# GLU of units 0 and 1 on shared weight tiles, tables stored in longer runs, and setup work moved

### What does this kernel compute?

```python
def s5_mixer(u, h0_re, h0_im, a_re, a_im, log_dt, b_re, b_im, c_re, c_im, d_skip, w_glu):
    ...                      # linear recurrence over time, 64 groups of 16 channels, 64 states each
    y = y.reshape(bsz, length, D_MODEL) + d_skip.astype(F32) * u.astype(F32)
    z = jax.nn.gelu(y).astype(u.dtype) @ w_glu          # [.., 1024] @ [1024, 2048]
    gate_in, gate = jnp.split(z, 2, axis=-1)
    out = gate_in * jax.nn.sigmoid(gate)
    return out, xr[:, -1].astype(h0_re.dtype), xi[:, -1].astype(h0_im.dtype)

x = x + y                                               # layer 0: y is the mixer's output
x = x + sqrelu_mlp(rmsnorm(x, norm_ffn[layer]), w_up[layer], w_down[layer])   # 1024 -> 4096 -> 1024
# layer 1: attention over a window of 128, then the same kind of MLP
```

### What was edited?

- GLU of unit 1 now runs among the tiles of GLU of unit 0, on the same four weight tiles, which are loaded once for both; unit 0's norm and unit 1's follow inside this work and inside unit 0's up. Unit 1 gets gate buffers of its own, and its residual rows are asked for ahead of GLU.
- The tables are stored by one DMA where there were three (W2, W3, W3s) or two (C, S), in runs of 6 and 8 KB for a partition; C and S share one tile, and so do the three W tables.
- The sample rows' small tensor HNu came by four DMAs whose runs are 32 bytes; now one DMA fetches it in 1 KB runs into HNr, asked for earlier, and a copy on ScalarE puts it in order.
- The first three weight tiles are asked for in block 5 of the loop, and no longer behind block 6.
- The sum of R0 and R02 moves from GpSimd to VectorE.
- Two casts move from the loop to behind it. Rotation work (ta, td, tst) is spread over blocks 0 to 2.

```diff
-        self.sTr = scr("sTr", [128, 16, 2, 4, 64], F32)
+        self.sTr = scr("sTr", [128, 16, 4, 2, 64], F32)
...
-        self.trC = sb("trC", [128, NG, 64], F32)
...
-        self.trS = sb("trS", [128, NG, 64], F32)
+        rotations = self.top
+        self.tr = sb("tr", [128, NG, 2, 64], F32)
...
-        self.tw = [dict(W2=sb("W2a", [128, 8, 128], BF16), W3=sb("W3a", [128, 8, 128], BF16), W3s=sb("W3sa", [128, 8, 128], BF16)) for i in range(2)]
+        self.tw = [sb("W23a", [128, 2, 3, 4, 128], BF16) for i in range(2)]
...
+        self.HNr = self.nc.alloc_sbuf_tensor_at("HNr", [128, 4, 128], BF16, offset=self.sb_base + tw2 + 4096)
...
-        P.extend([("sns",)] + [("xq", 0, r) for r in range(4)] + [("snu",)] + [("xq", 0, r) for r in range(4, 8)] + [("ml", 0, 0), ("ml", 0, 1), ("xr0", 0), ("xr0", 1)])
-        P.extend([("w1", 0, 0), ("w2", 0, 0), ("td", 0), ("w3", 0, 0), ("xn", 0, 0), ("xn", 0, 1), ("w1", 0, 1), ("w2", 0, 1), ("ml", 1, 0), ("w3", 0, 1), ("cast",), ("cast",), ("xn", 0, 2), ("sbo",), ("xn", 0, 3)])
+        P.extend([("sns",)] + [("xq", 0, r) for r in range(4)] + [("snu",)] + [("xq", 0, r) for r in range(4, 8)] + [("sbo",), ("ml", 0, 0), ("ml", 0, 1), ("xr0", 0), ("xr0", 1)])
+        P.extend([("w1", 0, 0), ("w2", 0, 0), ("td", 0), ("w3", 0, 0), ("xn", 0, 0), ("xn", 0, 1), ("w1", 0, 1), ("w2", 0, 1), ("ml", 1, 0), ("w3", 0, 1), ("cast",), ("cast",), ("xn", 0, 2), ("xn", 0, 3)])
...
-        P.extend([("sut",), ("sh0", 0), ("sh0", 1)])
+        P.extend([("sh0", 0), ("sh0", 1), ("shw", 0), ("shw", 1), ("sbp",), ("sut",), ("du", 0)])
...
-            P.extend([("sx", g)] + self.merge(self.s5_block(g), self.tables(g)) + ([("shw", 0), ("shw", 1)] if g == 0 else []) + [("sy", g)] + ([("tg", g - 1)] if g else []))
+            P.extend([("sx", g)] + self.merge(self.s5_block(g), self.tables(g)) + ([("wl", n) for n in range(self.WEIGHTS)] if g == 5 else []) + [("sy", g)] + ([("tg", g - 1)] if g else []))
...
-                P += [("xr", 0), ("sdu",), ("vt",)] + [("wl", n) for n in range(self.WEIGHTS)]
+                P += [("xr", 0), ("sdu",), ("vt",)]
...
-        P.extend([("xld", 1, 0), ("xld", 1, 1), ("sho", 0), ("sho", 1)])
-        for j in range(4):
-            heavy = glu(0)[4 * j:4 * j + 4]
-            if j == 3:
+        P.extend([("xr", 1), ("xld", 1, 0), ("xld", 1, 1), ("sho", 0), ("sho", 1), ("cast",), ("cast",)])
+        rows = self.s5_norm(1)
+        for n, (u, j) in enumerate(((0, 0), (0, 1), (1, 0), (0, 2), (1, 1), (0, 3), (1, 2), (1, 3))):
+            heavy = glu(u)[4 * j:4 * j + 4]
+            if (u, j) == (0, 3):
...
-            spread(heavy, self.s5_norm(1)[max(j - 1, 0) * 4:j * 4])
-            P.extend(([("sge",), ("sgt",), ("shs",)] if j == 0 else [("gains",)] if j == 1 else []) + [("sgl", j)])
-        P.extend(rest)
+            if (u, j) == (1, 2):
+                spread(heavy, rest[:-4])
+            elif (u, j) == (1, 3):
+                spread(heavy[:2], rest[-4:])
+                P.extend(heavy[2:])
+            else:
+                spread(heavy, rows[:3] if n else [])
+                rows = rows[3:] if n else rows
+            if u == 0:
+                P.extend(([("sge",), ("sgt",), ("shs",)] if j == 0 else [("gains",)] if j == 1 else []) + [("sgl", j)])
...
             if u == 0:
-                first = self.s5_norm(1)[12:] + first
+                first = self.merge(rows, chain(0, 1)) + first
             if u:
                 first.insert(0, ("rst", u - 1))
-            if u < 7:
+            if 0 < u < 7:
                 first += [("",)] * (8 - len(first))
                 first.insert(len(first) // 3, ("xr", u + 1))
-            else:
+            elif u == 7:
                 first += self.attend(range(0, 3), (0, 4))
...
                 spread(up(0, u), first)
-            if u < 7:
+            if u == 0:
+                second = self.merge(turns(0, 1), second[:16]) + second[16:]
+            elif u < 7:
                 spread(glu(u + 1)[:12], between)
...
-        B = [("ta", 1), ("td", 2), ("tst", 1), ("ta", 2), ("td", 3), ("tst", 2), ("ta", 3), ("tst", 3)] if g == 0 else []
-        C = [("cast",)] if g < 7 else []
+        B = ([("ta", g + 1)] + ([("td", g + 2)] if g < 2 else []) + [("tst", g + 1)]) if g < 3 else []
+        C = [("cast",)] if g < 6 else []
...
-            return [s for s in self.s5_steps(g, first, last) if s[0] not in ("tabe", "tabt", "tabw")]
+            return [s for s in self.s5_steps(g, first, last) if s[0] not in ("tabe", "tabt", "tabw") and s != ("du", 0)]
...
-                "glu": lambda u, i: [("glu", u, i // 4)], "kvq": lambda u, i: [("kvq", u, i // 4)], "o": lambda u, i: [("o", u, i // 4)]}
+                "glu": lambda u, i: [("glu", u if u > 1 else 0, i // 4)], "kvq": lambda u, i: [("kvq", u, i // 4)], "o": lambda u, i: [("o", u, i // 4)]}
...
             w.wait_ge(*S["r0_summed"].at((7, 1)))
+            w.wait_ge(*S["m_made"].at((3, 1)))
+            w.wait_ge(*S["trig_stored"].at(1))
         if t[0] == "up":
...
-        for k, key in enumerate(("W2", "W3", "W3s")):
-            e.dma_start(out=m.sWy[:, 2 * g:2 * g + 2, k], in_=tw[key][:].rearrange("p (h q) k -> p h q k", h=2)).then_inc(*S["tw_stored%d" % (g % 3)].dma(g))
+        e.dma_start(out=m.sWy[:, 2 * g:2 * g + 2], in_=tw[:]).then_inc(*S["tw_stored%d" % (g % 3)].dma(g))
...
-        gs = slice(p * 16, (p + 1) * 16)
...
-        for k, src in enumerate((m.trC, m.trS)):
-            e.dma_start(out=m.sTr[:, 4 * p:4 * p + 4, k], in_=src[:, gs].rearrange("p (b q) k -> p b q k", b=4)).then_inc(*S["trig_stored"].dma(p))
+        e.dma_start(out=m.sTr[:, 4 * p:4 * p + 4], in_=m.tr[:, p * 16:(p + 1) * 16].rearrange("p (b q) s k -> p b q s k", b=4)).then_inc(*S["trig_stored"].dma(p))
...
         elif u:
-            self.all_stored(w)
+            w.wait_ge(*S["lt_made"].at((7, 1)))
+            w.wait_ge(*S["r0_summed"].at((7, 1)))
         else:
...
-        e.activation(out=m.trC[:, gs], in_=m.trS[:, gs], func=AF.Abs).then_inc(*S["trig_made"].up())
-        e.activation(out=m.trS[:, gs], in_=m.trS[:, gs], func=AF.Sin, scale=-TWO_PI_SAFE).then_inc(*S["trig_made"].up())
+        e.activation(out=m.tr[:, gs, 0], in_=m.tr[:, gs, 1], func=AF.Abs).then_inc(*S["trig_made"].up())
+        e.activation(out=m.tr[:, gs, 1], in_=m.tr[:, gs, 1], func=AF.Sin, scale=-TWO_PI_SAFE).then_inc(*S["trig_made"].up())
...
-        e.activation(out=m.trC[:, gs], in_=m.trC[:, gs], func=AF.Sin, scale=-TWO_PI_SAFE, bias=m.quarter[:]).then_inc(*S["trig_made"].up(p))
+        e.activation(out=m.tr[:, gs, 0], in_=m.tr[:, gs, 0], func=AF.Sin, scale=-TWO_PI_SAFE, bias=m.quarter[:]).then_inc(*S["trig_made"].up(p))
...
             w.wait_ge(*S["glu_added"].at((u, 12 + r)))
+            if u == 1:
+                w.wait_ge(*S["n_turned"].at((0, 0, 3)))
         elif tag == 1:
...
+        if u == 1 and i == 0:
+            w.wait_ge(*S["y_summed"].at((7, 1)))
...
-        e.activation(out=m.sg[i % 4], in_=m.banks[b][:, 256:512], func=AF.Sigmoid).then_inc(*S["glu_gate"].up((u, i)))
+        e.activation(out=self.gate(u, i), in_=m.banks[b][:, 256:512], func=AF.Sigmoid).then_inc(*S["glu_gate"].up((u, i)))
...
         e.tensor_tensor(out=m.R02[:], in0=ins_b(m.BC[3][:, gs, :], 2, 8), in1=ins_b(m.c2R[:, gs, :], 3, 16), op=ALU.mult).then_inc(*S["r0_made"].up((g, h)))
+        w.wait_ge(*S["r0_made"].at((g, h)))
+        e.tensor_tensor(out=R0[:], in0=R0[:], in1=m.R02[:], op=ALU.add).then_inc(*S["r0_summed"].up((g, h)))
 
...
             e.tensor_tensor(out=t[:], in0=ins_b(m.BC[1][:, part, :], 2, 8), in1=ins_b(m.c2L[:, part, :], 3, 16), op=ALU.mult).then_inc(*S["lt_made"].up((g, h)))
-        w.wait_ge(*S["r0_made"].at((g, h)))
-        e.tensor_tensor(out=m.R0[h][:], in0=m.R0[h][:], in1=m.R02[:], op=ALU.add).then_inc(*S["r0_summed"].up((g, h)))
 
...
         w.wait_ge(*S["su_stored"].at("all"))
-        for t in range(4):
-            e.dma_start(out=m.HNu[:, :, t, :], in_=m.sU[:, t].rearrange("k (g c) -> k g c", c=16)).then_inc(*S["su_loaded"].dma("all"))
+        e.dma_start(out=m.HNr[:], in_=m.sU[:]).then_inc(*S["su_loaded"].dma("all"))
+
+    def act_sbp(self, e, w):
+        m, S = self.m, self.S
+        w.wait_ge(*S["su_loaded"].at("all"))
+        e.copy(out=m.HNu[:].rearrange("p g t c -> p t g c"), in_=m.HNr[:].rearrange("p t (g c) -> p t g c", c=16)).then_inc(*S["su_placed"].up("all"))
 
...
+    def gate(self, u, i):
+        return (self.m.sg1 if u == 1 else self.m.sg)[i % 4]
```

More of the change, by code:

```diff
@@ L59 @@
 for _engine, _names in (("pe", "a_turned bc_turned w1_made w2_made w3_turned"), ("act", "act_setup a_copied c_out trig_made w1_out w3_cast w3s_out"),
-                        ("dve", "dve_setup b_out trig_frac r0_made w2_out"), ("pool", "lt_made r0_summed")):
+                        ("dve", "dve_setup b_out trig_frac r0_made r0_summed w2_out"), ("pool", "lt_made")):
     for _n in _names.split():
@@ L239, in lay_out @@
```

(37 more changed lines are left out.)

### What did one profiled run look like?

The page is one execution under the profiler, slowest core; times in us unless marked ns, Lnnn a source line. Parts: engine busy times, 40 slices in busy tenths (PEclk is TensorE's granted clock), DMA queues, the critical chain, the costliest instruction groups (busy, mean ns, idle before and its releaser), DMA issues.

```text
span 3049.9 us, 48576 instructions; the slowest of 8 cores (3026.3 to 3049.9 us)
## 1 busy us (share of the span) xinstructions
PE 2774.6 (91%) x16471; PEld 1413.3 (46%) x16771; DVE 1245.3 (41%) x2170; ACT 1112.0 (36%) x2107; POOL 1054.3 (35%) x1212
## 2 busy tenths in 40 slices
PE   4675699798999899999999899999999999999998
PEld 3563345344444445444444444444444444444453
DVE  5794246434343434320243444443434344543301
ACT  5332432343325232413252552626253444524120
POOL 4452473535526363515130221304040312206140
PEclk9786899999999999999999999999999999999999
DMA  7999887789678896746544535435454545355234
GB/s 128 167 142 173 194 241 220 210 219 251 191 199 252 228 250 196 231 154 206 195 153 166 168 137 167 164 129 205 140 187 145 188 143 192 117 163 147 100 125 142
DMA packets 167213, 543.29 MB, mean 178 GB/s; under 512 B 22108, under 2 KB 89980, under 8 KB 124796
## 3 DMA queue, kind: packets, MB, share of 16 engines
q1 hardware_dynamic: 111084, 494.80, 50.7%
q0 software_dynamic: 51152, 45.09, 12.2%
q10 hardware_dynamic: 4736, 0.26, 0.1%
HBM read 535.85 MB, written 96.14 MB: 207 GB/s over the span
## 4 chain that ended last, share of the span: by engine, by line
PE 80%; DMA 6%; DVE 4%; issue 4%; POOL 3%; ACT 2%; another core or an unknown queue 1%; SPq 0%; DVEq 0%; ACTq 0%; POOLq 0%
PE bank L1380 27%; PE bank L1370 26%; PE bank L1390 7%; PE bank L1401 5%; PE bank L1411 4%; DMA W<-wup 2%; DMA trb<-sTr 2%; PE bank L1361 1%; PE bank L1439 1%; DMA xst<-xp 1%; PE bank L2324 1%; PE bank L1451 1%; PE bank L1309 1%; DMA HNu<-sU 1%
## 5 line engine op out<-in xcount | busy, mean ns | idle before, releaser
L1370 PE MATMUL bank<-XT,W 128*128 128x512 bf16 x3974 | 931.2, 384 | 55.1 <-ACT Hh L1621 12.4
L1380 PE MATMUL bank<-W,Hh 128*128 128x512 bf16 x3979 | 918.8, 381 | 7.7 <-issue 2.1
L2010 POOL TENSOR_TENSOR Hh<-Hh 128x512 bf16<-128x512 bf16 x512 | 548.8, 1076 | 718.5 <-ACT Hh L1621 717.3
L1370 PEld LDWEIGHTS bank<-XT,W 128*128 128x128 bf16 x4096 | 386.5, 99 | 493.2 <-issue 88.4
L1380 PEld LDWEIGHTS bank<-W,Hh 128*128 128x128 bf16 x4096 | 388.5, 98 | 445.2 <-issue 23.0
L1621 ACT ACTIVATE Hh<-bank 128x512 bf16<-128x512 f32 x512 | 305.6, 597 | 624.7 <-PE bank L1370 622.2
L1882 DVE TENSOR_TENSOR scf<-bank,bias 128x512 f32<-128x512 f32 x248 | 160.3, 685 | 357.7 <-PE bank L1439 354.9
L1681 ACT ACTIVATE exb<-scf 128x512 bf16<-128x512 f32 x248 | 151.0, 625 | 234.1 <-DVE scf L1882 171.0
L1390 PE MATMUL bank<-W,XTg 128*128 128x512 bf16 x1003 | 225.9, 385 | 7.8 <-DMA W<-wglu 3.3
L1932 POOL TENSOR_SCALAR rstd<-ssq 128x1 f32<-128x1 f32 x96 | 25.4, 265 | 512.4 <-ACT HNt L1604 507.3
L1390 PEld LDWEIGHTS bank<-W,XTg 128*128 128x128 bf16 x1024 | 100.8, 99 | 131.4 <-issue 15.2
(11 more groups left out here) (372 smaller groups left out, 3012.8 us busy)
## 6 DMA issues: line engine op xcount, KB each, us to landing
W<-wup SPq DMA_DIRECT2D x128, 1024.0 KB, 7.2
W<-wdn SPq DMA_DIRECT2D x128, 1024.0 KB, 5.1
W<-wglu SPq DMA_DIRECT2D x32, 1024.0 KB, 6.8
W<-wkvq SPq DMA_DIRECT2D x24, 1024.0 KB, 5.3
wyb<-sWy SPq DMA_DIRECT2D x48, 384.0 KB, 8.7
wup<-w_up POOLq DMA_DIRECT2D x16, 1024.0 KB, 54.9
wdn<-w_down POOLq DMA_DIRECT2D x16, 1024.0 KB, 68.0
R<-xp SPq DMA_DIRECT2D x8, 2048.0 KB, 18.4
```

The lines of the kernel that those rows point to most:

```text
L1370: ins = e.matmul(m.banks[b][:, 0:512], lhsT=W[:, kt, (ft % 4) * 128:(ft % 4 + 1) * 128], rhs=m.XT[:, kt, :], start=(kt == 0), stop=(kt == 7))
L1380: ins = e.matmul(m.banks[b][:, 0:512], lhsT=m.Hh[:, ft, r * 128:(r + 1) * 128], rhs=W[:, f, :], start=(ft == 0), stop=(ft == 31))
L2010: e.tensor_tensor(out=m.Hh[:, ft, :], in0=m.Hh[:, ft, :], in1=m.Hh[:, ft, :], op=ALU.mult).then_inc(*S["squared"].up((l, u, ft)))
```

### How fast was the old version?

| | us |
|---|---|
| three runs | 3419.43, 3504.39, 3056.51 |
| median | 3419.43 |
| the profiled execution, its own time | 3051.48 |
| its span on the slowest core | 3049.9 |
| spans of the eight cores | 3026.3 to 3049.9 |
| TensorE (PE) busy | 2774.6 (91%) |
| VectorE (DVE) busy | 1245.3 (41%) |
| ScalarE (ACT) busy | 1112.0 (36%) |
| GpSimd (POOL) busy | 1054.3 (35%) |

### What happened to the run time?

The kernel now needs 0.57% less time.

| | before | changed |
|---|---|---|
| median of 7 runs, us | 3067.02 | 3040.37 |
| lowest and highest, us | 3048.70 to 3504.39 | 3030.75 to 3438.29 |
| ratio, 95% interval | | 0.9943, 0.9916 to 0.9971 |
| the profiled execution, its own time | 3051.48 | 3047.7 |
| its spans, slowest core and mean of eight | 3049.9, 3038.8 | 3046.1, 3022.9 |

The account below looks back on a forecast made before the run. It took TensorE to bound the kernel from 385 us, and VectorE, TensorE and full DMA queues before that. Wins of 11, 15 and 15 us less 3 lost made 38 us off 3056: 3018 us, range 2992 to 3046.

Parts of the forecast that it names:

- 11 us for the small copy HNu: Setup: fetched in 1 KB runs, asked for earlier and used later, the copy leaves the path; 11 us won of 16.99.
- 15 us for the casts and stores: Loop and its end: two casts leave the loop and wider stores relieve the queues; 15 us won of 21.0.
- R's sum on VectorE, 3 us lost: Mixer loop: sixteen operations add 11 us to a nearly full VectorE but save hops to GpSimd; 3 us lost net.
- the 11 us of added work: Mixer loop: R's sum adds sixteen operations of about 685 ns to VectorE, 11 us, before saved hops.
- the price of 685 ns: Mixer loop: cost assumed per added VectorE operation of R's sum, the page's mean for such a size.
- saved hops: Mixer loop: moving R's sum takes away hops to GpSimd, where 1280 ns is the mean, leaving 3 us lost.
- GLU on shared tiles, 15 us won: 284 to 385 us: unit 1's GLU fills TensorE's 27.6 us idle, four 1 MB tiles not read again; 15 us won.
- None of that work is changed: From 385 us TensorE is busy 111.66 of 115 us with unchanged work, so only the first 385 us can gain.
- The rival named in the prediction, that the stalls only move: Loop and setup: unit 1's rows R, 2 MB, meet casts in full queues; about 3060 us, no chance of its own.
- Its other half, that VectorE's 11 us are paid in full: Mixer loop, same rival: VectorE already sets the pace, so the sum's 11 us all count; about 3060 us.

### Why was the prediction wrong?

It forecast 38 us off 3056, and 17 were measured: right in the side, wrong in the size. By step:

- **The steps that failed: 11 us for the small copy HNu and 15 us for the casts and stores.** The setup was to bring 23 us net (11 + 15 - 3). With all but the GLU part the mean core gained 8.2 us (4.1 to 12.4), and GLU's first weights came 7 to 8 us earlier.
  - *The copy.* The chain's piece of 16.99 us runs from the issue of the load to its landing, but TensorE, with other work at hand, waited 3.5 us for it on that very core, and 3.2 us in the mean of eight (6.1 us in a second profile). The mixer's first product moved from 79.2 and 82.5 us to 76.8 us: 2.4 to 5.7 us, not 11.
  - *The casts.* The pieces of 6.47 and 14.57 us were read from the slowest core, where GpSimd waits 22.4 us for casts; the mean of eight cores is 15.0 us (11.5 in a second profile). With all casts back in the loop GLU started 10.5 us later, so the move did win two thirds of the 15 us in its place; but at the end of unit 7 only 1.8 us of it could be seen, and the kernel's ratio was 0.9934 beside 0.9943. At the end of the kernel the move is worth nothing that these runs can resolve. That stores in longer runs relieve the queues was not seen: with them in place and all casts in the loop, GLU started at 279.0 us, no earlier than before (275.7 and 276.8).
- **R's sum on VectorE, 3 us lost.** With the sum back on GpSimd GLU started 3.0 us earlier, as forecast, and the kernel took the same time within the intervals (0.9946). Up to GLU's first weights VectorE was busy for 211.9 us, 12.7 to 12.9 us more than before and 16.1 us more than with the sum back on GpSimd, so the 11 us of added work were about right, if a little low. That the net came to 3 us was partly luck: the price of 685 ns was that of a product with one input in a PSUM bank, while the sum, both inputs in SBUF, took 1.17 us in the mean, and no saved hops were seen that would have paid for it. TensorE waited 43.1 us for R's sum where it had waited 18.7 and 19.2 us.
- **GLU on shared tiles, 15 us won.** At down(0,0), the first step behind GLU and the first up, it was more, 19 us: with GLU back at its old place that mark lies at 441.1 us, and at 422.1 us with the change. Some 13 of the 19 go with the shared tiles (with tiles of its own the same order waits 20.3 us for W), some 6 with the filled waits. At the end of the kernel it is less, about 7 to 12 us: 8.7 us (1.9 to 15.5) with the GLU part alone, 7 by difference of the ratios (0.9943 and 0.9965), and 11 to 12 by difference of the mean cores (19.4 us with only the sum put back, 20.5 us with only the casts put back, less 8.2 us).
- **"None of that work is changed" behind 385 us, so that only the first 385 us can change,** failed too. GLU of unit 1 itself stood there: in the mean core it began at 420.6 us before, and the change takes its 28 us away from that place. And from down(0,0) to the end of unit 7 the changed kernel takes 1218.0 us where the kernel before took 1207.9 and 1209.7 us with the same matmuls. TensorE's waits account for 5 to 8 us of that, those for the tiles of up for 2 to 4; what delays them is open.

The main cause of the measured outcome: about half of the gain comes from the shared GLU tiles and the order that allows them (0.9966 with that part alone), about half from the earlier end of the setup (0.9965 without that part). The shared tiles themselves carry the GLU half: with the new order but own tiles the mean core gained 10.0 us in two runs, little more than the 8.2 us without any of the GLU part. The forecast was too high by the setup: 23 us were counted and 8 came, for the copy and the casts were priced from pieces of the chain, and R's sum took 3 us back.

Why the casts' 10.5 us do not last is not shown. The DMA queues are full where the stalls were taken out (share 1.02 before and 1.05 after from 150 to 250 us on the slowest cores), and some waits for loads did appear there: in the mean core ScalarE waits 3.2 us for the sample rows where it waited for none, and GpSimd 7.1 us for R. Others did not grow: ScalarE waits 13.3 us for the first rows of x, 14.7 before. The rival named in the prediction, that the stalls only move, fits the casts, though no run shows where they went. Its other half, that VectorE's 11 us are paid in full, did not come true: taken back, the sum moved GLU's start by 3 us. For the tiles it was wrong.

### What carries over to other kernels?

A piece of the chain gives the length of a transfer, not what its removal wins: read beside it what the engine itself waited, and on all cores, not on the slowest. Undo one part at a time: taking back the casts or R's sum left a difference that the runs could not resolve, taking back the GLU part cost half of the gain. Price an operation that moves to another engine by the operands that it will have there, and look at who waits for it. Follow the gain at marks along the whole kernel, but hold a drift of a few us against a second profile of the same kernel and against the mean of all its runs: here a third of the lead at down(0,0) was gone at the end of unit 7, and part of that may be the executions that were profiled.

### What did the runs show of the hardware?

An operation of VectorE with both inputs in SBUF is often held up while GpSimd works, and one that reads a PSUM bank is not. Both kinds, with GpSimd beside them, in the changed kernel (start, length, engine, operation):

```profile
211.27 0.69 DVE L1806 TENSOR_TENSOR yt<-bank,du 128x512 f32<-128x512 f32 x1 [0.22 <-PE bank L1341]
211.87 0.68 DVE L1742 TENSOR_TENSOR R<-Ca,c1R 128x512 f32<-128x512 f32 x1
212.47 2.62 DVE L1743 TENSOR_TENSOR R<-Cb,c2R 128x512 f32<-128x512 f32 x1
215.20 3.01 DVE L1745 TENSOR_TENSOR R<-R,R 128x512 f32<-128x512 f32 x1
```

```profile
212.10 2.45 POOL L2018 TENSOR_TENSOR du<-HN,Dv 128x1024 f32<-128x1024 bf16 x1 [10.18 <-DVE yt L1806]
214.49 0.83 POOL L1968 DMA_DIRECT2D wdn<-w_down  x1
215.28 1.12 POOL L1978 TENSOR_TENSOR Lt<-Ba,rr 128x512 f32<-128x512 f32 x1
216.30 0.67 POOL L1982 TENSOR_TENSOR L2a<-Bb,c2L 128x256 f32<-128x256 f32 x1
216.87 0.67 POOL L1982 TENSOR_TENSOR L2b<-Bb,c2L 128x256 f32<-128x256 f32 x1
```

From 90 to 262 us, on all cores, the R operations take 0.69 us alone and 1.79 us in the mean (3.20 at most) where they overlap one of GpSimd; those on a bank take 0.68 us either way. In the kernel before it was the products Hm that met GpSimd (1.74 us in the mean, 3.09 at most), and the moved sum changed which operations are slowed: with R's three operations on VectorE they took 53.3 us in all (23.8 us for two before), the products Hm 25.4 us (44.2 before). The Trainium skill, "SBUF — State Buffer", section "SBUF: two separate sides", says that VectorE with two SBUF inputs and GpSimd take the pair of ports that they share as a lock for a whole instruction, when GpSimd's reads SBUF, and that the one that starts first gets it. The trace agrees on both. Of the 117 R operations that overlap one of GpSimd, the 24 that began while GpSimd had nothing running all took 0.68 us; of the other 93, 68 took over 1 us, and each of these ends 0.55 to 0.70 us behind an operation of GpSimd. What it adds is that the wait can outlast one operation: the sum at 215.20 us, begun beside a DMA issue on GpSimd, ends 0.67 us behind the last of the three that follow.

TensorE's clock was granted at one of two levels, 2.4 and 1.2 GHz, and a share between them is the mean of a stretch. On the slowest cores it was 0.93 from 284 to 385 us in the changed kernel and 0.83 before. In the mean core the share goes with the filled gaps: 0.84 with TensorE busy for 70 us of these 101 us (before), 0.87 with 75 us (new order, own tiles), 0.94 with 87 us (the full change).
